# Expert up weights in blocks of 1024 columns, the down product nine items behind, the scatter in four pieces

**Profile.** How to read it: one execution, slowest core, us unless ns; L and a number is a source line. 1 busy time by engine, 2 the same in 40 slices (tenths; PEclk the granted TensorE clock), 3 DMA queues, 4 the chain that set the end, 5 groups by cost and what they waited for, 6 DMA issues and landing times.

```text
span 1412.6 us, 20049 instructions
## 1 busy us (share of the span) xinstructions
PE 1382.5 (98%) x6948; PEld 1168.3 (83%) x6948; DVE 1134.0 (80%) x1076; ACT 907.4 (64%) x855; POOL 177.6 (13%) x301
## 2 busy tenths in 40 slices
PE   8999999999999999999999999999999999999995
PEld 6889999978888888888888888888888888888883
DVE  6677555567769889888988988898898889889885
ACT  6646433346466777676776777677677766767772
POOL 2311000002101111111111111111111111111110
PEclk9999999999999999999999999999999999999998
DMA  9348666542439999998999999899999989999992
GB/s 306 108 136 272 189 191 186 191 146 92 161 133 343 390 358 341 364 375 319 361 385 349 349 362 375 321 362 382 342 358 362 374 329 351 387 332 365 365 341 75
DMA packets 199586, 417.89 MB, mean 296 GB/s; under 512 B 13133, under 2 KB 39861, under 8 KB 199541
## 3 DMA queue, kind: packets, MB, share of 16 engines
q1 hardware_dynamic: 163844, 287.99, 58.2%
q0 software_dynamic: 35504, 129.25, 24.3%
q10 hardware_dynamic: 192, 0.05, 0.0%
HBM read 416.21 MB, written 1.05 MB: 295 GB/s over the span
## 4 chain that ended last, share of the span: by engine, by line
PE 94%; DVE 2%; issue 2%; POOL 1%; ACT 1%; POOLq 0%; DVEq 0%; ACTq 0%
PE pb L1729 43%; PE pb L1750 21%; PE pb L1377 21%; PE pb L1690 2%; PE pb L1737 2%; PE pb L1704 1%; PE pb L1476 1%; PE pb L1488 1%; DVE s13l L918 1%; POOL arena L534 1%; PE pb L1383 0%; PE pb L1393 0%; PE pb L1669 0%; DVE arena L1100 0%; PE pb L1516 0%
## 5 line engine op out<-in xcount | busy, mean ns | idle before, releaser
L918 DVE TENSOR_TENSOR s13l<-w,s13h 128x2048 fp32r<-128x2048 f32 x269 | 614.5, 2284 | 37.4 <-PE pb L1377 32.5
L596 ACT ACTIVATE s13h<-w 128x2048 fp32r<-128x2048 f32 x269 | 512.8, 1912 | 41.1 <-DMA w<-in_moe_w 40.9
L1729 PE MATMUL pb<-s13h,hT_h 128*128 128x512 f32 x896 | 354.8, 396 | 1.7 <-DVE hT_l L1266 1.7
L1729 PE MATMUL pb<-s13h,hT_l 128*128 128x512 f32 x896 | 349.3, 390 | 0.0
L1729 PE MATMUL pb<-s13l,hT_h 128*128 128x512 f32 x896 | 348.8, 389 | 0.0
L924 DVE TENSOR_TENSOR s2l<-w,s2h 128x1024 fp32r<-128x1024 f32 x246 | 299.8, 1219 | 7.3 <-ACT s2h L603 5.8
L603 ACT ACTIVATE s2h<-w 128x1024 fp32r<-128x1024 f32 x246 | 258.2, 1051 | 7.4 <-DMA w<-in_moe_w 7.4
L554 POOL DMA_DIRECT2D w<-in_moe_w x224 | 118.9, 531 | 901.8 <-DVE s2l L924 889.0
L1729 PEld LDWEIGHTS pb<-s13h,hT_l 128*128 128x128 f32 x896 | 168.2, 188 | 35.8
L1729 PEld LDWEIGHTS pb<-s13h,hT_h 128*128 128x128 f32 x896 | 168.3, 188 | 35.1 <-DVE s13l L918 2.1
L1729 PEld LDWEIGHTS pb<-s13l,hT_h 128*128 128x128 f32 x896 | 168.5, 188 | 33.1
(11 more groups left out here) (244 smaller groups left out, 1465.7 us busy)
## 6 DMA issues: line engine op xcount, KB each, us to landing
w<-in_moe_w SPq DMA_DIRECT2D x224, 1024.0 KB
w<-in_moe_w POOLq DMA_DIRECT2D x224, 512.0 KB, 6.6
w<-in_dense_w SPq DMA_DIRECT2D x40, 512.0 KB
w<-in_w_in SPq DMA_DIRECT2D x15, 1024.0 KB
w<-in_dense_w POOLq DMA_DIRECT2D x21, 512.0 KB, 5.1
w<-in_w_out SPq DMA_DIRECT2D x8, 1024.0 KB
w<-in_dense_w SPq DMA_DIRECT2D x4, 384.0 KB
x_sb<-in_x SPq DMA_DIRECT2D x2, 512.0 KB, 4.7
```

Source lines behind the costliest of these rows:

```text
L596: nc.scalar.activation(s13h[:, n % HI], w13_wide[n % R13], ACT.Copy).then_inc(w13_hi, 1)
L918: V.tensor_tensor(s13l[:, n % LO], w13_wide[n % R13], s13h[:, n % HI].bitcast(fp32), ALU.subtract).then_inc(w13_lo, 1)
L1729: ins = mm(pb[:, q // 2, :], y[:, x, :], v[:, k, :], start=x == 0 and i == 0, stop=x == KD - 1 and i == 2)
```

**Old kernel.**

| | before |
|---|---|
| median of 3 runs, us | 1415.86 (1415.37 to 1417.57) |
| the profiled execution, us | 1414.55, its span 1412.6 |
| TensorE matmul busy (PE) | 1382.5 us, 98% |
| VectorE busy (DVE) | 1134.0 us, 80% |
| ScalarE busy (ACT) | 907.4 us, 64% |
| granted TensorE clock, mean | 0.993 |
| DMA, mean over the span | 296 GB/s, 417.89 MB |
| chain that ended last | PE 94%; up matmuls 43%, down matmuls 21% |

**Computes.**

```python
D_MODEL, SEQ, N_EXPERTS, TOP_K, D_FF_EXPERT = 1024, 256, 8, 2, 3584

def swiglu(t, w1, w3, w2):
    return (jax.nn.silu(t @ w1.astype(t.dtype)) * (t @ w3.astype(t.dtype))) @ w2.astype(t.dtype)

def moe_ffn(h, w_router, w1, w3, w2):
    B, S, D = h.shape
    t = h.reshape(-1, D)
    logits = (t @ w_router.astype(t.dtype)).astype(jnp.float32)
    top_v, top_i = lax.top_k(logits, TOP_K)
    gate = jax.nn.softmax(top_v, axis=-1)
    combine = jnp.sum(jax.nn.one_hot(top_i, N_EXPERTS, dtype=jnp.float32) * gate[..., None], axis=1)
    out = jnp.zeros_like(t)
    for e in range(N_EXPERTS):
        out = out + combine[:, e:e + 1].astype(t.dtype) * swiglu(t, w1[e], w3[e], w2[e])
    return out.reshape(B, S, D)
```

**Modification.** The up weights of an expert come in blocks of 1024 columns (the last has 512). In the wide blocks an item is two contraction tiles by 1024 columns, so that a row of the load is 4 KB where it was 2 KB; items stay at 1 MB and 28 a step. An up item fills two banks at once, and silu and `product` take a block of 1024 columns in two instructions. The down product runs nine items behind the up product, where it was five. The scatter has four pieces with one bank (7), where it had two of two banks each; TensorE issues them at c = 10, 11, 12, 13, and each but the first waits until VectorE has added the one before it. VectorE adds them at c = 11, 12, 13, 14, after the `low13` of that turn of the loop.

```diff
-NB = DFE // 512
-LAG = 5
+NB = -(-DFE // 1024)
+NG = N2 // 4
+LAG = 9
+NR = 2 * NT
+LAST_BANKS = (2, 3, 7, 1)
+
+def item(c):
+    b = min(c // 8, NB - 1)
+    wide = b < DFE // 1024
+    q = c - 8 * b
+    return b, (q // 4 if wide else q // 2), (q % 4 if wide else q % 2), wide
+
+def last_item(b, w):
+    return 8 * b + (4 * w + 3 if b < DFE // 1024 else 2 * w + 1)
...
# the loads (SyncE)
-                    sp.dma_start(w13_wide[n],
-                                 w[0, bass.ds(e, 1), a * KH * P:(a + 1) * KH * P, b * 512:(b + 1) * 512]
+                    ks, fs = (2, 1024) if wide else (4, 512)
+                    sp.dma_start(to, w[0, bass.ds(e, 1), part * ks * P:(part + 1) * ks * P, b * 1024:b * 1024 + fs]
...
# VectorE
-            def add_scattered(j, t, bank=2):
-                dve.wait_ge(sct_ps, j * NT + (t + 1))
-                for half in range(2):
...
-                ins.then_inc(x_moe, 1)
+            def add_scattered(j, i, bank=7):
+                dve.wait_ge(sct_ps, j * NR + (i + 1))
+                t, c = i // 2, slice(i % 2 * 512, i % 2 * 512 + 512)
+                V.scalar_tensor_tensor(out=x_sb[:, t, c], in0=pb[:, bank, :],
+                                       scalar=comb[:, bass.ds(j, 1), t], in1=x_sb[:, t, c],
+                                       op0=ALU.mult, op1=ALU.add).then_inc(x_moe, 1)
...
+            def ups(j, c, last):
+                for b in range(NB):
+                    if c % N13 == (last_item(b, 1) + 1) % N13 and not (c == LAG - 1 and b == 0):
+                        product(j if c <= N13 else j + 1, b)
+                if c + 1 < N13 or not last:
+                    low13(j, W13_MOE + c + 1)
...
                 for c in range(LAG, N13):
-                    if c % 4 == 0:
-                        product(j, c // 4 - 1)
                     if c % 4 == 1:
-                        turned_low(j, c // 4 - 1)
-                    if c == 8:
-                        add_scattered(j, 0)
-                    if c == 10:
-                        add_scattered(j, 1)
-                    if c + 1 < N13 or not last:
-                        low13(j, W13_MOE + c + 1)
+                        turned_low(j, (c - LAG) // 4)
+                    ups(j, c, last)
+                    if LAG + 2 <= c < LAG + 2 + NR:
+                        add_scattered(j, c - LAG - 2)
                     low2(j, W2_MOE + c - LAG + 1)
...
# TensorE
-            def scatter(j, t, bank=2):
-                if t == 0:
+            def scatter(j, i, bank=7):
+                t, half = i // 2, i % 2
+                if i == 0:
                     pe.wait_ge(yl_r, j + 1)
                     pe.wait_ge(ohT_r, j + 1)
-                elif bank == 2:
-                    pe.wait_ge(x_moe, j * NT + t)
...
+                elif bank == 7:
+                    pe.wait_ge(x_moe, j * NR + i)
...
-                for k in range(KH):
-                    x = KH * (q % 2) + k
+                for k in range(ks):
+                    x = ks * part + k
                     for i, (y, v) in enumerate(((xsel_h, h), (xsel_h, l), (xsel_l, h))):
-                        ins = mm(pb[:, q // 2, :], y[:, x, :], v[:, k, :],
-                                 start=x == 0 and i == 0, stop=x == KD - 1 and i == 2)
+                        for f in range(fs // 512):
+                            ins = mm(pb[:, 2 * which + f, :], y[:, x, :], v[:, k, f * 512:f * 512 + 512],
+                                     start=x == 0 and i == 0, stop=x == KD - 1 and i == 2)
...
                 for c in range(LAG, N13):
-                    if c == 6:
-                        scatter(j, 0)
-                    if c == 9:
-                        scatter(j, 1)
+                    if LAG + 1 <= c < LAG + 1 + NR:
+                        scatter(j, c - LAG - 1)
                     up(j, c)
                     down(j, c - LAG)
...
                     if c % 4 == 0:
-                        turn(j, c // 4 - 1)
+                        turn(j, (c - LAG + 1) // 4)
```

More of the change, by code:

```diff
@@ L178, in trunk @@
         gainb = carve(D)
-        sq_scratch = arena[:, at[0]:at[0] + D]
-        m_sil = carve(2 * UF)
-        m_g = carve(2 * UF)
+        sq_scratch = arena[:, at[0] + D:at[0] + 2 * D]
         gT_h = sb("gT_h", [P, 2, SEQ], fp32r)
@@ L199, in trunk @@
         assert at[0] <= XT_AT
+        m_sil = carve(1024)
+        m_g = carve(1024)
         top_i = sb("top_i", [P, NT, 8], u32)
@@ L435, in load_expert @@
                 for c in range(N13):
-                    b, w, a = c // 4, (moe_w1, moe_w3)[c % 4 // 2], c % 2
-                    n = (W13_MOE + c) % R13
+                    b, which, part, wide = item(c)
+                    w, n = (moe_w1, moe_w3)[which], (W13_MOE + c) % R13
+                    ks, fs = (2, 1024) if wide else (4, 512)
+                    to = w13_wide[n].rearrange("p k f -> p (k f)").rearrange("p (k f) -> p k f", k=ks)
                     sp.wait_ge(w13_lo, j * N13 + (W13_MOE + c - R13 + 1))
-                    sp.dma_start(w13_wide[n],
-                                 w[0, bass.ds(e, 1), a * KH * P:(a + 1) * KH * P, b * 512:(b + 1) * 512]
+                    sp.dma_start(to, w[0, bass.ds(e, 1), part * ks * P:(part + 1) * ks * P, b * 1024:b * 1024 + fs]
                                  .rearrange("e (k p) f -> p (e k) f", p=P)).then_inc(w13_rdy[n], 32)
@@ L813, in gathered_high @@
                 act.wait_ge(gx_ps, j * 2 + (i + 1))
-                nc.scalar.activation(xsel_h[:, 4 * i:4 * i + 4, :], pb[:, 2 + i, :]
+                nc.scalar.activation(xsel_h[:, 4 * i:4 * i + 4, :], pb[:, 1 + 2 * i, :]
                                      .rearrange("p (k s) -> p k s", k=4), ACT.Copy).then_inc(xh_r, 1)
@@ L829, in silu @@
             def silu(j, b):
-                act.wait_ge(s13_used, j * N13 + done13(W13_MOE + 4 * b + 1))
+                act.wait_ge(s13_used, j * N13 + done13(W13_MOE + last_item(b, 0)))
                 if isinstance(j, int) and b == 0:
@@ L835, in silu, with turned_high @@
                     act.wait_ge(eg_r, j * NB + b)
-                nc.scalar.activation(m_sil, pb[:, 0, :], ACT.Silu).then_inc(esil_r, 1)
-            def turned_high(j, b):
-                act.wait_ge(egT_ps, j * NB + (b + 1))
+                n = 1 if b < NB - 1 else 0
+                for h in range(n + 1):
+                    ins = nc.scalar.activation(m_sil[:, h * 512:h * 512 + 512], pb[:, h, :], ACT.Silu)
+                ins.then_inc(esil_r, 1)
+            def turned_high(j, r):
+                act.wait_ge(egT_ps, j * NG + (r + 1))
                 nc.scalar.activation(eT_h, pb[:, 6, :].rearrange("p (b s) -> p b s", b=4), ACT.Copy).then_inc(gTh_r, 1)
@@ L845, in _ @@
                 high2(0, W2_MOE + m)
[L846 to L849, removed]
+            for c in range(2, LAG):
+                high13(0, W13_MOE + c + 2)
+                if c == 4:
+                    silu(0, 0)
+            def ups(j, c, last):
+                if c + 2 < N13 or not last:
+                    high13(j, W13_MOE + c + 2)
+                for b in range(NB):
+                    if c % N13 == last_item(b, 0) + 1:
+                        silu(j if c < N13 else j + 1, b)
             def step(j, last):
@@ L854, in step @@
                     if c % 4 == 1:
[L855 to L859, removed]
+                        turned_high(j, (c - LAG) // 4)
+                    ups(j, c, last)
                     high2(j, W2_MOE + c - LAG + 2)
@@ L867, in step @@
                     gathered_high(j + 1, 1)
-                for c in range(LAG):
-                    if c == 1:
-                        turned_high(j, NB - 1)
+                for c in range(N13, N13 + LAG):
+                    if c % 4 == 1:
+                        turned_high(j, (c - LAG) // 4)
                     if not last:
[L872 to L876, removed]
+                        ups(j, c, last)
+                    if c - LAG + 2 < N2 or not last:
+                        high2(j, W2_MOE + c - LAG + 2)
                 act.wait_ge(s2_used, j * N2 + done2(W2_MOE + N2 - 1))
@@ L884, in _ @@
             step(last_step, True)
-            act.wait_ge(x_moe, last_step * NT + (NT + 1))
+            act.wait_ge(x_moe, last_step * NR + (NR + 2))
             link(nc.scalar.activation(xs[:, 0, :], x_sb[:, 0, :], ACT.Square, accum_out=ss[:, 0:1]))
@@ L1265, in gathered @@
                     ks = slice(4 * i, 4 * i + 4)
-                    V.tensor_tensor(xsel_l[:, ks, :], pb[:, 2 + i, :].rearrange("p (k s) -> p k s", k=4),
+                    V.tensor_tensor(xsel_l[:, ks, :], pb[:, 1 + 2 * i, :].rearrange("p (k s) -> p k s", k=4),
                                     xsel_h[:, ks, :].bitcast(fp32), ALU.subtract).then_inc(xsel_r, 1)
-            def add_scattered(j, t, bank=2):
-                dve.wait_ge(sct_ps, j * NT + (t + 1))
-                for half in range(2):
[L1274 to L1277, removed]
-                ins.then_inc(x_moe, 1)
```

(111 more changed lines are left out.)

**Effect.** Slower: a run takes 9.7% more time than it did.

The changed kernel takes 1554.18 us (median of 4 runs, 1553.2 to 1555.34), beside 1416.28 us for the kernel before: a ratio of 1.097, with a 95% interval of 1.0956 to 1.0983. It is 138 us slower, far above the predicted range of 1468 to 1503 us.

The account below looks back on a forecast made before the run. The prediction took TensorE to bound the expert stage and added 70 us of scatter stops and 2 us for the longer lag: 1416 + 72 = 1488 us, range 1468 to 1503 us.

Parts of the forecast that it names:

- TensorE bounds the expert stage, and neither 4 KB rows nor matmuls in pairs help it: Expert stage: TensorE busy 100 us of 100; lighter DMA and up matmuls sharing a stationary operand in pairs gain nothing.
- The three stops at the scatter, forecast as 8.8 us a step: TensorE waits for VectorE's additions at pieces 1, 2, 3: at least 7.3 us, plus 1.5 us for late start and hand-overs.
- the floor for pieces 1 and 2: Scatter pieces 1 and 2: VectorE needs 3.0 us, TensorE has a 1.36 us down item left; stall of 1.6 us each.
- the sum for piece 3: Scatter piece 3, c = 13: `turned_low` also stands ahead of the addition; 0.6 + 0.6 + 2.2 + 0.7 = 4.1 us.
- Eight times 8.8 us are the cost of the scatter, 70 us: Scatter over all steps: 8 x 8.8 us of TensorE stops add 70 us to the kernel.
- The scatter is what changes on the path in a step, and nothing else: Within a step on TensorE's path: only the scatter was named as changing; counts of matmuls, transposes and scatter products stay.
- 2 us for the longer lag at start and end: Kernel's start and end: four up items alone, then four down items alone, add an estimated 2 us.
- The way to the other side, additions hidden behind the items: Scatter: VectorE finds each piece early enough, TensorE is unchanged, time stays at 1415 us; chance within 0.2% 0.04.

**Why the prediction had the scatter's stops right and the time wrong.**

The changed kernel took 1554.2 us where 1488 us were forecast, in a range of 1468 to 1503 us. The main cause of the 138 us over the kernel before: the scatter was issued in four pieces of one bank in four consecutive turns, and VectorE added each piece behind the `low13` of its turn, the split of an up item, which itself can't start until TensorE has finished an earlier up item. Putting this scatter alone into the kernel before cost 110 us (1416.1 to 1526.1 us); putting the addition ahead of `low13` in the changed kernel took 91 us away (1554.2 to 1463.2 us). The second cause is the `product` of the last block, ahead of the split of the next up weights: moved behind it, 32 us went (1554.2 to 1522.0 us). With both moved the kernel took 1429.7 us, so the two orders hold 124.5 of the 138 us. Of the 13.6 us that stay, about 8.5 are a short stop that is left at the first piece that waits (piece 1). The forecast was 66 us too low: some 32 us in the price of the scatter's stops, 32 us in the stop at the step boundary, and about 3 us at start and end.

- **TensorE bounds the expert stage, and neither 4 KB rows nor matmuls in pairs help it: right.** With both orders mended, TensorE's busy time a step was 123.69 us, against 123.23 before. DMA did get lighter (its share a step 0.94 where it was 0.97), but in neither kernel did TensorE wait for a load there: its waits from 480 us on all ended with VectorE.
- **The three stops at the scatter, forecast as 8.8 us a step: right.** 1.6 us each was the floor for pieces 1 and 2, and 4.1 us the sum for piece 3; the trace has 2.98, 1.69 and 4.27, in all 8.94 us. Piece 1 is above the floor because VectorE comes late out of the step's start, as was said: the `low13` ahead of that addition began with no idle time before it, while the next one began after 4.03 us of idling.
- **Eight times 8.8 us are the cost of the scatter, 70 us: too small.** This step of the prediction took the idle time for the whole price. The idle time itself was right (8.9 us a step), but the scatter alone, put into the kernel before, cost 110 us. In the changed kernel, with the last `product` moved so that only the scatter's stops are left, a full step took 136.0 us, which is 12.8 us more than before, or about 102 us in eight steps. What the sum left out is mainly the clock: TensorE's granted clock fell to near its lower level behind some stops, in one step to 0.60 over 4.3 us behind the first and 0.52 over 3.5 us behind the third, which cost 3.4 us there. And about 0.3 us of each stop, by estimate, is hidden where the last matmul overlaps it.
- **The scatter is what changes on the path in a step, and nothing else: wrong, a miss of reading.** The prediction didn't go through the conditions of `product`. In the blocks of 512 it waited for a `turn` four turns back in TensorE's order. With the lag of nine the transposes of a block come four turns later, and the last block, being narrow, is done only four turns after the one ahead of it. So its `product` waits for the transposes at the end of the same turn, and holds up `low13` behind it: a stop of 2.98 us at each of seven step boundaries, 32 us with what follows.
- **2 us for the longer lag at start and end: too small, but small.** With both orders mended the kernel is 13.6 us over the one before; 8.5 are the stop of 1.22 us that is left at piece 1 in seven steps, so about 5 us fall to start and end. There the down items wait twice for the split transposes (3.0 us in all), where they did once (1.5 us), and the last scatter waits 1.2 us for an addition.
- **The way to the other side, additions hidden behind the items: it fell.** But it is what an addition ahead of `low13` nearly reaches: that wait went from 63.4 us to 6.5.

On the clock, the Trainium skill ("TensorE: Matmul & The Clock Gate", Part 1) says that a gate halves the array's clock according to how busy the engine has been lately. This case's trace agrees: 1.00 in a step without stops, and 0.50 to 0.57 behind all eight stops of 4.27 us in the changed kernel. Behind its stops of 2.98 us the granted clock fell in some cases and stayed at 1.00 in others, as the last section shows.

**What to carry to other kernels.**

When a wait is put between two engines that both run in program order, list what stands ahead of the awaited instruction on the other engine, with the condition of each: one that waits for the first engine closes a loop, and the first engine then pays for the whole queue ahead. A work item that the bounding engine needs at once belongs ahead of everything that waits for that engine; here two moved calls, with no work removed, were worth 124.5 us. And price a stop of TensorE at more than its idle time: here 8.9 us of stops a step cost 12.8 us.

**What the hardware showed beyond that.**

The same stop isn't always followed by the same slow stretch. In the changed kernel the granted clock was near its lower level behind all eight stops of 4.27 us, and 1.00 behind all eight of 1.7 us. Behind the stops of 2.96 to 2.98 us it was low eight times in fourteen: at three of the seven step boundaries, and at five of seven first stops of the scatter. Behind the remaining first stop, 2.32 us long, it was 1.00.

What it costs can be read from the same work at either clock: behind the boundary stop of 2.98 us, twelve up matmuls took 3.01 us in one step of the changed kernel, and 4.61 us in a step of the kernel with the addition moved (2.72 us at full clock without a stop). The full steps of the changed kernel differ with it: 139.6 to 139.7 us where the clock was low behind the first stop alone, 140.6 where it was low behind the boundary stop alone, and 141.2 where it was low behind both. Those of the kernel before are all 123.2 to 123.3 us. What decides it wasn't tried.
